# Softmax mixers and output projection as one program, with other places for the late weight loads

### What is the reference?

```python
y_a = dsa_mixer(...)             # top-256 keys by an indexer, latent keys and values, softmax
y_b = swa_sink_mixer(...)        # banded softmax with sinks
y_c = stick_breaking_mixer(...)  # stick-breaking attention
y = jnp.concatenate([y_a.reshape(b, lp, W_A) * jax.nn.silu(g_a),
                     y_b.reshape(b, lp, W_B) * jax.nn.silu(g_b),
                     y_c.reshape(b, lp, W_C) * jax.nn.silu(g_c)], axis=-1)   # 1536 columns
return x + jnp.einsum('bte,ed->btd', y, w_out).astype(x.dtype)              # w_out: 1536 x 1024
...
h = rmsnorm(h, final_norm_g)
```

### Which lines change?

The two programs become one. Seven late weight tiles (6, 5, 4, then 0 to 3) have their loads issued by SyncE in the softmax program: 6 after the scores of the last g = 1 step are taken, 5, 4, x and the norm's row after the last scores, 0 to 3 after the last value products. x and the scratch of the squares lie in the space of the latent queries, and the result is written over x. The early products of g = 0 (tiles 8 to 11) are cut in three: tile 8 after step S, tile 9 ahead of the last values, tiles 10 and 11 after them. The closing transposes of the last group stand behind tile 7. In step S the exponentials stand ahead of the copies. The order of the products of the seven late tiles is kept.

```diff
+LATE_OUT = [6, 5, 4]
+LAST_OUT = list(range(4))
...
 def plan(s):
...
-            middle = len(both) // 2
+        middle = 0 if s == S else len(both) // 2
             return both[:middle] + ([("exp", s - 1)] if 1 <= s <= S else []) + both[middle:]
...
 # sync, in the softmax program
+        def load_late(k):
+            signal = late_in[(LATE_OUT + LAST_OUT).index(k)]
+            sp.dma_start(out_weights(h_hi, h_lo, plain, k)[0], t["w_out"][P * k:P * k + P, :]).then_inc(signal, 16)
+
+        sp.wait_ge(dve_unit, taken_by_dve[last_unit[closes[2]] + 1])
+        load_late(6)
+
+        sp.wait_ge(pe_unit, len(units))
+        load_late(5)
+        load_late(4)
+        sp.dma_start(final.work, t["x_own"][0:MINE, :].rearrange("(g p) n -> p g n", g=GROUPS)).then_inc(final.x_in, 16)
+        sp.dma_start(final.g_row[:], t["final_norm_g"].partition_broadcast(P)).then_inc(final.g_in, 16)
+
+        sp.wait_ge(pe_pv, len(both_banks))
+        sp.wait_ge(va_done, V_UNITS)
+        for k in LAST_OUT:
+            load_late(k)
...
 # tensor
+                elif what == "out":
+                    c = tr.groups[i][1][1]
+                    if closers[c] == ("lat", 0):
+                        continue
+                    if closers[c] == ("lat", 1):
+                        early_products(pe, 0, EARLY_OUT[1:2])
+                    while due:
+                        values(due.pop(0))
+                    transposes(i)
...
+            if s == S:
+                early_products(pe, 0, EARLY_OUT[:1])
...
+        closing.early_products(pe, 0, EARLY_OUT[2:])
+        closing.early_products(pe, 1, EARLY_OUT)
+
+        closing.wait_mixed(pe, AHEAD_OUT[0], 0)
+        for g in range(GROUPS):
+            out_products(nc, ps, h_hi, h_lo, plain, y_mixed, AHEAD_OUT[0], g, ALL, False, False)
+        closing.closing_transposes(pe, 2 * GROUPS - 1)
+        for k, g, cs in products:
+            if g == 0 or k in LAST_OUT:
+                closing.wait_late_weights(pe, k)
+            if k in LAST_OUT:
+                closing.wait_mixed(pe, k, g)
+            ins = out_products(nc, ps, h_hi, h_lo, plain, y_mixed, k, g, cs, False, k == LAST_OUT[-1])
...
 # scalar
+            if s == S + 1:
+                for k in LATE_OUT:
+                    late_high(k)
             if s - LAG - 2 in closing:
                 high_part(closing[s - LAG - 2])
+        for k in LAST_OUT:
+            late_high(k)
+        high_part(len(closers) - 1)
...
 # vector
+            if s == S + 1:
+                for k in LATE_OUT:
+                    late_low(k)
+            elif s == S + LAG + 1:
+                for k in LAST_OUT:
+                    late_low(k)
...
+def late_high(k):   # ScalarE: waits for the load of k, then
+            nc.scalar.activation(hi, raw, ACT.Copy).then_inc(late_hi_done, 1)
+def late_low(k):    # VectorE: waits for late_high(k), then
+            nc.vector.tensor_tensor(lo, raw, hi.bitcast(F32), ALU.subtract).then_inc(late_lo_done, 1)
```

More of the change, by code:

```diff
@@ L1837 @@
 AHEAD_OUT = [7]
+LATE_OUT = [6, 5, 4]
+LAST_OUT = list(range(4))
+Final = namedtuple("Final", "work g_row x_in g_in")
+Closing = namedtuple("Closing", "early_products closing_transposes wait_late_weights wait_mixed")
 def out_weights(h_hi, h_lo, plain, k):
@@ L2319, in project_out, with sb, sem @@
-def project_out(nc, ps, t, h_hi, h_lo, plain, eye, y_mixed, out):
+    def sb(name, shape, dt=F32):
+        return ctx.enter_context(nc.sbuf_tensor("a_" + name, shape, dt))
+    def sem(name):
+        return ctx.enter_context(nc.semaphore("a_" + name))
+    at = mixer_places(h_hi, h_lo, plain)
+    ca, wuv_hi, wuv_lo = (at[n] for n in ("ca", "wuv_hi", "wuv_lo"))
+    qb, kb, vb, sel, dist, far = (at[n] for n in ("qb", "kb", "vb", "sel", "dist", "far"))
+    band, gate, nslope, sink = (at[n] for n in ("band", "gate", "nslope", "sink"))
@@ new lines, in softmax_mixers, with plan @@
+    exp_done, pe_T, act_T, pe_pv = sem("exp_done"), sem("pe_T"), sem("act_T"), sem("pe_pv")
+    y_done, gated_done = sem("y_done"), sem("gated_done")
+    y_hi_done, y_lo_done = sem("y_hi_done"), sem("y_lo_done")
+    dve_step, pT_zeroed = sem("dve_step"), sem("pT_zeroed")
+    block = ctx.enter_context(nc.Block())
+    def plan(s):
+        a = (0 if s == 0 else first_unit[s] - lead(s)) if s < S else 0
+        some = [("unit", u) for u in range(a, last_unit[s] + 1)] if s < S else []
+        step = tr.by_step[s - LAG] if LAG <= s < S + LAG + 2 else []
+        banks = [("banks", bs) for bs in in_twos([b for b in step if not tr.is_out(b)])]
+        banks += [("out", b) for b in step if tr.is_out(b)]
+        both = mix(some, banks)
+        middle = 0 if s == S else len(both) // 2
+        return both[:middle] + ([("exp", s - 1)] if 1 <= s <= S else []) + both[middle:]
@@ new lines, in lead, with first_bank, slot, scores_of @@
+    def lead(s):
+        return first_unit[s] - (last_unit[s - 1] + 1)
+    def first_bank(u):
+        return 2 * ((u + 1) % SLOTS)
+    def slot(u):
+        return ps[:, first_bank(u):first_bank(u) + 2, :].rearrange("p a b -> p (a b)")
+    def scores_of(u):
+        _, _, c0, c1 = units[u]
+        return ps[:, first_bank(u):first_bank(u) + 2, 0:(c1 - c0) // 2]
+    def band_at(i):
+        return BANK * (i // 2) + BAND * (i % 2)
+    def turned(b):
+        if b in metas:
+            return pT_meta[:, metas.index(b) % META_BUFS, :]
+        return pT[:, tr.slot[b] % T_BUFS, :]
@@ new lines, in value_tiles, with work, parts, _ @@
+    def value_tiles(i):
+        return [0] if i == V_UNITS - 1 else [2 * i + 1, 2 * i + 2]
+    def work(c, part):
+        kind, g = closers[c]
+        return plain["y_" + kind][:, part, g, :]
+    def parts(c, part):
+        kind, g = closers[c]
+        return y_mixed[kind][:, part, g, :]
+    @block.sync
+    def _(sp):
+        for i, k in enumerate(AHEAD_OUT + EARLY_OUT):
+            if k in AHEAD_OUT:
+                sp.wait_ge(far_done, GROUPS)
+            elif k == EARLY_OUT[0]:
+                sp.wait_ge(pe_unit, last_unit[2 * BANDS - 1] + 1)
+            elif k == EARLY_OUT[-1]:
+                sp.wait_ge(y_done, 2)
+                sp.wait_ge(va_done, V_UNITS)
+            sp.dma_start(out_weights(h_hi, h_lo, plain, k)[0], t["w_out"][P * k:P * k + P, :]).then_inc(w_in[i], 16)
+        def load_late(k):
[9 more added lines that the diff above has]
+        sp.wait_ge(pe_pv, len(both_banks))
+        sp.wait_ge(va_done, V_UNITS)
+        for k in LAST_OUT:
+            load_late(k)
@@ new lines, in _, with wait_slot @@
+    @block.gpsimd
+    def _(pool):
+        nc.gpsimd.memset(pT_meta[:], 0.0).then_inc(pT_zeroed, 1)
+        for i, k in enumerate(AHEAD_OUT + EARLY_OUT):
+            raw, hi, lo = out_weights(h_hi, h_lo, plain, k)
+            pool.wait_ge(w_in[i], 16)
+            nc.gpsimd.tensor_copy(hi, raw).then_inc(w_hi_done, 1)
+            pool.wait_ge(w_hi_done, i + 1)
+            nc.gpsimd.tensor_tensor(lo, raw, hi.bitcast(F32), ALU.subtract).then_inc(w_lo_done, 1)
+    def wait_slot(engine, u):
+        kind, i, _, _ = units[u - SLOTS]
+        if kind == "v":
+            engine.wait_ge(va_done, i + 1)
+        else:
+            engine.wait_ge(dve_unit, taken_by_dve[u - SLOTS + 1])
@@ new lines, in early_products, with wait_read, closing_transposes @@
+    def early_products(pe, g, ks):
+        if g == 0 and ks[0] == EARLY_OUT[0]:
+            pe.wait_ge(dve_unit, taken_by_dve[-1])
+            pe.wait_ge(w_lo_done, len(AHEAD_OUT + EARLY_OUT))
+            pe.wait_ge(stick_lo_done, 1)
+        for k in ks:
+            out_products(nc, ps, h_hi, h_lo, plain, y_mixed, k, g, range(D_MODEL // BANK), k == EARLY_OUT[0], False)
+    def wait_read(engine, b):
+        engine.wait_ge(gated_done if tr.is_out(b) else act_T, tr.rank[b] + 1)
+    def closing_transposes(pe, c):
+        b = tr.of_out(c)
+        wait_read(pe, b - T_BANKS)
+        bank = ps[:, 4 + b % T_BANKS, :]
+        pe.wait_ge(y_done, c + 1)
+        for h in range(HEADS):
+            out = bank[DH * (h % 2):DH * (h % 2) + DH, P * (h // 2):P * (h // 2) + P]
+            ins = nc.tensor.matmul(out, ones[:], diagonal[:, h, :], start=True, stop=True)
+        ins.then_inc(pe_T, 1)
@@ new lines, in _, with fill, transposes, values @@
+    @block.tensor
+    def _(pe):
+        def fill(u):
+            kind, s, c0, c1 = units[u]
+            if u >= SLOTS:
+                wait_slot(pe, u)
+            elif first_bank(u) == 0:
+                pe.wait_ge(qa_lo_done, 1)
+            if kind == "v":
+                for i, k in enumerate(value_tiles(s)):
+                    a = key_tile(k)[0]
+                    for j, (c, w) in enumerate(((0, wuv_hi), (1, wuv_hi), (0, wuv_lo))):
+                        ins = nc.tensor.matmul(slot(u)[:, BANK * i:BANK * i + BANK], ca[:, c, a:a + P], w,
+                                               start=j == 0, stop=j == 2)
+            elif kind == "band":
+                _, g, b = steps[s]
```

(234 more changed lines are left out.)

581 lines of the change are left out of this document (127 added, 454 removed).

### What did one profiled run look like?

How to read it: one execution, slowest core, us unless ns; L and a number is a source line. 1 busy time by engine, 2 the same in 40 slices (tenths; PEclk the granted TensorE clock), 3 DMA queues, 4 the chain that set the end, 5 groups by cost and what they waited for, 6 DMA issues and landing times. The chain is left out here.

```text
span 675.2 us, 11607 instructions; the slowest of 8 cores (665.5 to 675.2 us)
## 1 busy us (share of the span) xinstructions
PE 618.0 (92%) x4427; PEld 552.7 (82%) x4427; DVE 424.8 (63%) x711; ACT 342.3 (51%) x658; POOL 108.2 (16%) x94
## 2 busy tenths in 40 slices
PE   2968999989989999999999999999989989998885
PEld 1858999989888899998788888787767978887764
DVE  4662665546845746799999966767684544443344
ACT  4452664645855644144454124565667457656142
POOL 0222131110002110112004252120032520000000
PEclk9999899998999999999999999999999999999998
DMA  8979878533435161223203869699701200000171
GB/s 226 264 213 239 230 217 249 174 85 120 142 102 152 56 169 56 81 98 107 77 1 96 187 173 194 155 245 285 180 2 32 95 32 2 1 2 1 52 261 63
DMA packets 80839, 86.31 MB, mean 128 GB/s; under 512 B 9120, under 2 KB 70112, under 8 KB 79632
## 3 DMA queue, kind: packets, MB, share of 16 engines
q1 hardware_dynamic: 78368, 78.65, 42.6%
q0 software_dynamic: 2416, 6.91, 3.2%
HBM read 61.99 MB, written 18.30 MB: 119 GB/s over the span
## 5 line engine op out<-in xcount | busy, mean ns | idle before, releaser
L134 PE MATMUL ps<-h_hi,key_weights 128*128 128x416 f32 (+1 forms) x320 | 86.1, 350 | 2.4 <-PEq L288 1.9
L1100 PE MATMUL ps<-key_weights,h_hi 128*128 128x512 f32 (+1 forms) x272 | 85.3, 395 | 0.2 <-DVE m_stage L1328 0.2
L521 PE MATMUL ps<-h_hi 128*128 128x256 f32 (+1 forms) x240 | 71.9, 300 | 9.0 <-DVE p_stage L748 6.7
L521 PE MATMUL ps<-h_lo,h_hi 128*128 128x256 f32 (+1 forms) x240 | 69.9, 291 | 0.0
L521 PE MATMUL ps<-h_hi,h_lo 128*128 128x256 f32 (+1 forms) x240 | 69.5, 289 | 0.0
L134 PEld LDWEIGHTS ps<-h_hi,key_weights 128*128 128x128 f32 x320 | 58.7, 188 | 3.1 <-issue 2.9
L1100 PEld LDWEIGHTS ps<-key_weights,h_hi 128*128 128x128 f32 (+1 forms) x272 | 49.4, 183 | 13.8 <-issue 0.7
L1735 DVE TENSOR_TENSOR_SCAN m_rem<-m_rem,key_raw 128x1024 f32<-128x1024 f32 x16 | 37.1, 2319 | 30.9 <-ACT m_rem L1685 30.9
L1281 DVE TENSOR_SCALAR_CACHE_REDUCE plain_ki<-plain_first_keys,m_small 128x2064 f16<-128x2064 f32 x24 | 56.5, 2355 | 0.0
L134 PE MATMUL ps<-h_lo,key_weights 128*128 128x416 f32 (+1 forms) x160 | 55.9, 349 | 0.0
L521 PEld LDWEIGHTS ps<-h_hi 128*128 128x128 f32 x240 | 47.3, 197 | 10.0 <-issue 7.2
(11 more groups left out here) (267 smaller groups left out, 1395.6 us busy)
## 6 DMA issues: line engine op xcount, KB each, us to landing
p_xt<-in_x SPq DMA_DIRECT2D x16, 512.0 KB, 7.6
plain_h_hi<-in_w_own SPq DMA_DIRECT2D x15, 512.0 KB, 6.5
plain_h_lo<-in_w_own SPq DMA_DIRECT2D x15, 512.0 KB, 7.9
s_k_c<-m_stage SPq DMA_DIRECT2D x32, 208.0 KB, 2.2
h_hi<-s_k_c SPq DMA_DIRECT2D x8, 516.0 KB, 15.1
key_raw<-in_w_key SPq DMA_DIRECT2D x8, 512.0 KB, 4.0
plain_h_lo<-in_w_out SPq DMA_DIRECT2D x8, 512.0 KB, 10.5
plain_h_lo<-plain_h_lo SPq DMA_DIRECT2D x16, 224.0 KB, 2.8
```

The costliest lines, as they stand in the source:

```text
L134: ins = nc.tensor.matmul(bank[:, 0:c1 - c0], w, h, start=k == 0 and j == 0, stop=k == KT - 1 and j == 2, skip_group_check=True)
L521: ins = nc.tensor.matmul(out, w, h, start=k == 0 and j == 0, stop=k == KT - 1 and j == 2)
L1100: ins = nc.tensor.matmul(out, h, w, start=k == 0 and j == 0, stop=k == KT - 1 and j == 2, skip_group_check=True)
```

### How long did it take before?

| what | us |
|---|---|
| time, median of 3 runs | 676.66 (675.57 to 689.85) |
| span of the profiled execution, slowest core (core 6) | 675.2 |
| spans of the 8 cores in it | 665.5 to 675.2 |
| TensorE matmul busy | 618.0 (92%) |
| VectorE busy | 424.8 (63%) |
| ScalarE busy | 342.3 (51%) |
| GpSimd busy | 108.2 (16%) |

### What was predicted before the run?

From the last softmax steps to the end TensorE sets the pace, with holes in front of it. Holes closed and clock kept give at most 6.7 us, less 0.7 us for small waits: 670.6 us, from 667.5 to 675.0 us.

### What happened to the run time?

Change in run time: +1.3%.

| what | before | after |
|---|---|---|
| time, median, us | 676.12 (673.61 to 689.85, 4 runs) | 684.44 (682.72 to 685.45, 4 runs) |
| ratio of the times, 95% interval | | 1.0129 (1.0091 to 1.0168) |
| span of the profiled execution, slowest core | 675.2 | 681.8 (core 7) |
| spans of the 8 cores in it | 665.5 to 675.2 | 659.2 to 681.8 |
| TensorE busy | 618.0 | 635.6 |

The kernel was slower by 1.3%, where 0.9% faster was forecast. TensorE was busy 17.6 us longer with the same 4427 matmuls. The view of all cores says where. Its columns are the span and the mean granted TensorE clock.

What follows compares the result with a forecast made beforehand.

Steps and rivals of the forecast that it cites:

- the 6.0 us that the forecast gained behind it: From the last softmax steps to the end: at most 6.7 us gained, less 0.7 us for small waits that remain.
- The loads leave the path: Late weights before the output products: loads there by 642 us, split three or four us later, needed near 649 us.
- TensorE needs the first of them about 21 us after the last values: Last four output weights: TensorE reaches the first near 649 us, the last value products ending near 628 us.
- Holes of 1.8, 1.5 and 1.9 us: TensorE idle at the last exponentials and copies (1.8), around the barrier (1.5) and before the last weights (1.9 us).
- 1.6 us of clock behind the last: 24 products after the weight wait took 7.39 us, elsewhere 5.83 us; an engine that never stops keeps its clock, gaining 1.6 us.
- Twelve early products fill the first hole: Last softmax steps: twelve products, half of 5.8 us, move into the 1.8 us hole, which early exponentials also shorten.
- The strongest way to the other side: Late weights ahead of gating delay TensorE, loads slow last copies, clock falls: some 10 us back, 681 us; no separate chance.

### Why the measured outcome and the prediction parted

The prediction was 670.6 us, with a range of 667.5 to 675.0 us; the measured median was 684.44 us.

**The main cause of the measured outcome** is TensorE's granted clock on two neighbouring cores (in one of the four executions on two pairs), in the first third of the kernel and ahead of everything that the change touches. In the profiled execution cores 6 and 7 ran at a granted clock of 0.80 from 40 to 210 us, where core 5 ran at 0.98; core 7 reached its last softmax scores at 630.60 us, the slowest core before at 617.00 us. That is 13.6 us lost, more than the 7.0 us that this core won behind that point: from there to the end it needed 51.2 us, the slowest core before 58.2 us. Run again without any edit the changed kernel took 670.53 us, and once more 671.3 us, 0.9% faster than before both times (ratios 0.9914 and 0.9911, intervals from 0.9875 to 0.9946 together). The kernel before had lowered clocks of this kind as well, in 3 of the 42 runs beside the experiments; the kernel before with nothing but its last exponentials moved had them in 4 of 10, the changed kernel with its first three late loads held back in 2 of 10, and without its early products in 1 of 9.

**What stays open.** The changed kernel had the low clock in 4 of 4 executions on the first occasion and in 1 of 15 later. That it can be had without the change is shown; why it clustered on the first occasion, and whether that chip or anything in the program makes it more frequent, is not. On that first occasion the kernel before ran four times, with one time of 689.85 us whose clocks are not on record. The two repeats were made on two different chips; which chip the first executions had is not on record. No run was made on what sets the low clock off.

**The step that failed**: the prediction took the part of the kernel ahead of the change to be worth the same time in both programs, and put no term and no width of its range on it. What the runs showed in its place is a loss of 13.6 us there, against the 6.0 us that the forecast gained behind it. The trace of before showed cores within 10 us of each other at clocks of 0.981 to 0.989, and nothing in it warned of a pair at 0.945; but one time of before, 689.85 us beside 676.66 and 675.57 us, did, and it was passed over.

Point by point, what it said of the changed part:

- *The loads leave the path.* Held. It expected the last four weights by 642 us and splits three or four us later; they were there between 633.68 and 637.56 us, split by 639.9 us and needed at 651.66 us. It had taken their 13 us from a trace in which they shared the queues with 3 MB of other loads (it counted two other weights and x; there were three, x and the norm's row). Alone, the first of the four was there 3.6 us after its issue; with all seven loads, x and the row issued together behind the last values it took 11.0 us.
- *TensorE needs the first of them about 21 us after the last values.* Held: with the last values done near 630.1 us it was 21.5 us.
- *Holes of 1.8, 1.5 and 1.9 us, and 1.6 us of clock behind the last.* Near in sum, but read from one core, the slowest. The holes are gone, 24 products take 5.66 us instead of 7.39 us, and the medians of the repeats are 5.8 and 6.2 us below those of before where 6.0 us was forecast. But from the last scores to the end the eight cores of before took 54.5 to 58.2 us, and the gain over the changed kernel's 51.2 to 51.3 us is 3.2 to 7.0 us, 5.4 us in the mean. What the sum missed is the clock on other cores: on four of the eight it fell behind the first hole, where 32 value products took 3.33 to 3.53 us instead of 1.97 us. That the sum of the slowest core comes so near the difference of the medians is partly luck.
- *Twelve early products fill the first hole.* Wrong in its share. With the products put back behind the last values the kernel took 671.37 us, the same as with them in the hole. The exponentials ahead of the copies had closed the hole alone: with this one line added to the kernel before the wait fell from 1.56 to 0.33 us, the clock no longer fell there on any core, and the time went down by 0.3%.
- *The strongest way to the other side, the splits of the late weights ahead of the gating, and a falling clock.* It did not happen in the changed kernel, but it is real and sits close by. With the first three late loads, x and the norm's row held back until the last values, like the other four, the kernel took 676.8 us, as long as before. On a core of 674.6 us TensorE stopped 2.94 us for the diagonal (the matrix of inverse sums for the closing transposes) behind the late splits, and the next 52 matmuls took 2.9 us longer, most of them at a granted clock of 0.50. So the early landing of the first three weights is what the gain hangs on: not for the sake of TensorE's own need of them, but since VectorE's program has their splits in front of the gating and the diagonal. That is read from the waits in the trace; no run moved the splits. The prediction's own number for this case, 681 us, was too high by 4 us.

### What carries over to other kernels?

When a kernel is slower after a change, look first at the granted clock and the span of every core, then at the stretch ahead of the first changed instruction: a difference that lies there is not the change's. Measure a change of 1% on more than one occasion before you explain it, and compare all cores, not only the slowest, from a common point of the program to their end. When a conversion is put ahead of other work in an engine's order, its load has to be early by that work's deadline and not by the deadline of its own reader; and one line that moves the last exponentials ahead of the copies can close a hole for which other work was to be moved.

### What did the runs show of the hardware?

The granted clock has a level between the two of 1.2 and 2.4 GHz here: 0.81 of full speed, held on two neighbouring cores for some 170 us while the other six had 0.96 to 0.98 in the mean at the same work. On core 7 it reads 0.81 in every stretch of 10 us from 80 to 210 us and in every stretch of 2 us from 100 to 130 us, so it is no mean of the other two. Products of one form slow down with it. From the groups by form between 100 and 180 us, core 7 and then core 5:

```profile
L521 PE MATMUL ps<-h_hi 128*128 128x256 f32 x98 | 30.4, 310 | 0.0
L540 PE MATMUL ps<-p_lat_hi,h_hi 128*128 128x192 f32 x72 | 22.1, 306 | 1.5 <-ACT p_latr L646 1.5
```

```profile
L540 PE MATMUL ps<-p_lat_hi,h_hi 128*128 128x192 f32 x96 | 26.9, 280 | 2.1 <-ACT p_latr L646 2.1
L521 PE MATMUL ps<-h_hi 128*128 128x256 f32 x85 | 24.3, 286 | 0.0
```

310 against 286 ns and 306 against 280 ns are 8 to 9% longer; 1/0.81 alone would make them 23% longer. In other runs four cores and even six were low at once, down to a mean clock of 0.810 over a whole execution (738.51 us).

The Trainium skill (TensorE: Matmul & The Clock Gate, Part 1) describes a limiter of peak current that takes a whole die to 13/16 of full clock, 0.8125, once three of its cores run dense matmuls. The traces agree with the level: 0.81 in most stretches of 20 us of cores 6 and 7. They differ on the rest, and the measurement decides: all eight cores run matmuls for over 90% of their spans in these kernels, in most runs the mean clock of every core is near 0.98 or above, and where the level is met it is often by a pair of neighbours while the other two cores of the die stay at 0.98 to 0.99.

The end of the kernel had a spread between cores that run the same program, and the clock goes with it. From the last scores to the end the eight cores took 54.5 to 58.2 us before. All had the stop of 1.56 us ahead of the last transposes. Behind it the granted clock fell to 0.50 (1.2 GHz) for about 3 us on cores 0, 1, 5 and 7 and stayed at 1.00 (2.4 GHz) on the other four; on cores 5 and 7 it fell a second time behind the stop at the barrier, and on core 6 behind the wait for the last weights. Cores 2, 3 and 4, where it never fell before the last product, are the three quickest (54.5 to 55.1 us). In the changed kernel it falls on no core before the last product, and all eight take 51.2 to 51.3 us. A kernel whose time is that of its slowest core gains from the narrower spread as well as from the shorter mean.
